# Three streamed weight blocks beside each attention item instead of two, in a GLA and NSA transformer layer

**Profiler page.** How to read it: one execution, slowest core, us unless ns; L and a number is a source line. 1 busy time by engine, 2 the same in 40 slices (tenths; PEclk the granted TensorE clock), 3 DMA queues, 4 the chain that set the end, 5 groups by cost and what they waited for, 6 DMA issues and landing times.

```text
span 846.9 us, 9538 instructions; the slowest of 8 cores (766.1 to 846.9 us)
## 1 busy us (share of the span) xinstructions
PE 764.8 (90%) x4156; PEld 393.8 (47%) x4156; DVE 202.4 (24%) x309; ACT 144.3 (17%) x213; POOL 243.8 (29%) x235
## 2 busy tenths in 40 slices
PE   6899999999999999999999999987877777877875
PEld 4875756666766665556344333322222223422221
DVE  5653662422253132332333110100000000000001
ACT  4622442121111121322232000200000000000000
POOL 6623443433233333442211222222112112122100
PEclk8999999999999999999999999999999999999999
DMA  8999999988879999999998999999999999999994
GB/s 246 403 415 415 366 387 387 397 329 322 349 255 370 402 357 384 399 426 426 431 402 328 386 430 430 431 431 431 430 430 430 430 431 432 430 431 431 430 431 176
DMA packets 34468, 331.29 MB, mean 391 GB/s; under 512 B 4085, under 2 KB 4213, under 8 KB 5754
## 3 DMA queue, kind: packets, MB, share of 16 engines
q0 software_dynamic: 31824, 321.93, 92.4%
q1 hardware_dynamic: 2458, 7.70, 2.6%
q10 hardware_dynamic: 144, 1.05, 0.5%
HBM read 330.13 MB, written 0.52 MB: 390 GB/s over the span
## 4 chain that ended last, share of the span: by engine, by line
PE 62%; DMA 34%; DVE 1%; ACT 1%; issue 1%; SPq 0%; DVEq 0%; POOLq 0%; ACTq 0%
PE bank L588 32%; DMA double<-wpairs,row_index 32%; PE bank L618 15%; PE bank L610 5%; PE bank L722 2%; PE bank L633 2%; DMA ring<-wstream,row_index 1%; PE bank L785 1%; PE bank L760 1%; DMA row_index<-rows 1%; PE bank L532 1%; PE bank L770 0%; PE bank L708 0%; PE bank L782 0%; PE bank L680 0%
## 5 line engine op out<-in xcount | busy, mean ns | idle before, releaser
L474 POOL DMA_INDIRECT ring<-wstream,row_index x135 | 146.6, 1086 | 233.8 <-PE bank L618 128.1
L588 PE MATMUL bank<-double,f_T 128*64 128x512 f32 (+1 forms) x768 | 161.0, 562 | 38.6 <-DMA double<-wpairs,row_index 38.6
L494 POOL DMA_INDIRECT double<-wpairs,row_index x86 | 85.4, 993 | 321.8 <-PE bank L588 257.9
L588 PE MATMUL bank<-ring,h_own_T 128*64 128x512 f32 x576 | 128.7, 596 | 0.0
L588 PEld LDWEIGHTS bank<-double,f_T 128*64 128x64 f32 x768 | 53.7, 136 | 141.3 <-issue 88.8
L618 PE MATMUL bank<-h_hi,w_hi 128*128 128x256 f32 x384 | 112.9, 294 | 7.1 <-DVE ring_lo L1279 7.1
L1279 DVE TENSOR_TENSOR ring_lo<-ring,w_hi 128x1024 fp32r<-128x1024 f32 x64 | 78.0, 1225 | 155.8 <-ACT w_hi L972 155.8
L618 PE MATMUL bank<-h_lo,w_hi 128*128 128x256 f32 x384 | 110.2, 287 | 0.0
L618 PE MATMUL bank<-h_hi,ring_lo 128*128 128x256 f32 x384 | 110.1, 287 | 0.0
L972 ACT ACTIVATE w_hi<-ring 128x1024 fp32r<-128x1024 f32 x64 | 67.4, 1057 | 237.8 <-PE bank L618 183.9
L588 PE MATMUL bank<-double,act_T 128*64 128x512 f32 x352 | 82.1, 609 | 24.0 <-DMA double<-wpairs,row_index 23.9
(11 more groups left out here) (182 smaller groups left out, 558.2 us busy)
## 6 DMA issues: line engine op xcount, KB each, us to landing
ring<-wstream,row_index POOLq DMA_INDIRECT x135, 9.7
x_T<-x_rows SPq DMA_DIRECT2D x4, 512.0 KB, 5.1
h_tok<-x_all SPq DMA_DIRECT2D x2, 1024.0 KB, 13.0
double<-wpairs,row_index POOLq DMA_INDIRECT x86, 38.7
ring<-wstream ACTq DMA_DIRECT2D x1, 1024.0 KB, 8.0
h_own_T<-own_rows SPq DMA_DIRECT2D x1, 512.0 KB, 11.1
ws<-wsmall SPq DMA_DIRECT2D x1, 512.0 KB, 17.4
w_gate_sb<-w_gate SPq DMA_DIRECT2D x1, 512.0 KB, 20.6
```

Source lines behind the costliest of these rows:

```text
L474: nc.gpsimd.indirect_dma_start(ring[PLACES[n][0]][:, :], None, stream_rows, bass.IndirectOffsetOnAxis(ap=row_index[:, 0:1], axis=0), eleme ...
L494: nc.gpsimd.indirect_dma_start(double[d][:, :], None, pair_rows, bass.IndirectOffsetOnAxis(ap=row_index[:, 0:1], axis=0), element_offset=m ...
L588: end = nc.tensor.matmul(acc_of(name)[j * T:(j + 1) * T, 0:width], stationary(name, k, j), w[:, i * width:(i + 1) * width], start=k == 0 a ...
```

**Timings so far.**

| | before |
|---|---|
| median of 3 runs | 849.16 us (848.32 to 849.28) |
| profiled execution, own time | 848.66 us |
| its span, slowest core (3) | 846.9 us |
| other working cores (1, 5, 7) | 846.7, 846.6, 846.8 us |
| cores on zeros | 766.1 to 767.7 us |
| TensorE busy | 764.8 us, 90% |
| ScalarE, VectorE, GpSimd busy | 144.3, 202.4, 243.8 us |
| DMA moved | 331.29 MB, mean 391 GB/s |
| TensorE waited for a pair of blocks, whole span | 62.6 us, 56 times, the longest 2.5 us |

**Task.**

```python
def rms_norm(x, g):
    xf = x.astype(jnp.float32)
    y = xf * lax.rsqrt(jnp.mean(xf * xf, axis=-1, keepdims=True) + RMS_EPS)
    return (y * g.astype(jnp.float32)).astype(x.dtype)
...
def nsa_mixer(q, kv, gate_logits, pe_k, w_ck1, w_ck2, pe_v, w_cv1, w_cv2):
    ...
    def block(i):
        ...
        s_c = jnp.einsum('bhgqd,bhcd->bhgqc', qb, k_cmp)
        p_c = masked_softmax(s_c, cmp_end[None, :] <= t[:, None])
        o_c = jnp.einsum('bhgqc,bhcd->bhgqd', p_c, v_cmp)
        ...
        p_s = masked_softmax(s_s, valid_sel)
        o_s = jnp.einsum('bhgqm,bhqmd->bhgqd', p_s, v_sel.reshape(B, Hk, Q, top_n * SLC_BLOCK, hd))
        ...
        p_w = masked_softmax(s_w, valid_w)
        o_w = jnp.einsum('bhgqk,bhkd->bhgqd', p_w, v_win)
        ...
        return gb[0] * o_c + gb[1] * o_s + gb[2] * o_w
...
def reference(x, g_mix, w_in, w_gla_gate, b_gla_gate, g_gla_out, pe_cmp_k, w_cmp_k1, w_cmp_k2,
              pe_cmp_v, w_cmp_v1, w_cmp_v2, w_proj_gla, w_proj_nsa, w_out, g_ffn,
              w_ffn_gate, w_ffn_up, w_ffn_down, g_final):
    ...
        h = rms_norm(x, g_mix[l])
        z = h @ w_in[l]
        gq, gk, gv, gr, glr, nq, nkv, ngate, mgate = jnp.split(z, split_points, axis=-1)
        o_gla = gla_mixer(gq, gk, gv, gr, glr, w_gla_gate[l], b_gla_gate[l], g_gla_out[l])
        o_nsa = nsa_mixer(nq, nkv, ngate, pe_cmp_k[l], w_cmp_k1[l], w_cmp_k2[l],
                          pe_cmp_v[l], w_cmp_v1[l], w_cmp_v2[l])
        gate_a, gate_b = jnp.split(jax.nn.sigmoid(mgate), 2, axis=-1)
        merged = gate_a * (o_gla @ w_proj_gla[l]) + gate_b * (o_nsa @ w_proj_nsa[l])
        x = x + merged @ w_out[l]
        h = rms_norm(x, g_ffn[l])
        x = x + (jax.nn.silu(h @ w_ffn_gate[l]) * (h @ w_ffn_up[l])) @ w_ffn_down[l]
    return rms_norm(x, g_final)
```

**Patch.** The number of own blocks beside each item goes from two to three. The 18 blocks that were there do not suffice for this, so the first six blocks of pnsa0 join them: with two ahead of the first item, items 0 to 6 have three blocks each (one ahead of the transposes, two behind them) and item 7 has one, ahead of its transposes. The rest of pnsa0, its blocks 6 and 7, follows the items. VectorE's gating of pgla0, which empties the accumulator that pnsa0 takes, moves from behind item 5 to behind item 3. The order of the blocks in the stream, the buffers and the number of instructions stay.

```diff
--- before.py
+++ after.py
@@ -108,7 +108,7 @@
 BUSY, OWN_STEPS = 4, 86
 OWN_BUSY, OWN_CMP = 58, 16
 WARM = 4
-NSA_LEAD, NSA_EACH = 1, 2
+NSA_LEAD, NSA_EACH, AHEAD = 1, 3, 6
 CMP_BLOCKS = 2 * CMP_LEN * CMP_HIDDEN // SB
 CMP_FROM = 20
 
@@ -838,7 +838,7 @@
                     after_step[s]()
 
 
-            between = iter(range(OWN_STEPS, OWN.index(("pnsa0", 0))))
+            between = iter(range(OWN_STEPS, OWN.index(("pnsa0", AHEAD))))
 
             def own_blocks(count):
                 for o in itertools.islice(between, count):
@@ -856,8 +856,8 @@
                 nsa_outputs(i)
             own_blocks(len(OWN))
 
-            def own_unit(name, hooks={}):
-                for b in range(UNIT_BLOCKS[name]):
+            def own_unit(name, hooks={}, first=0):
+                for b in range(first, UNIT_BLOCKS[name]):
                     own_block(OWN.index((name, b)))
                     if b in hooks:
                         hooks[b]()
@@ -888,7 +888,7 @@
                 for u in range(U):
                     take_gains(f"g_fin{u}", 1 + u)
 
-            own_unit("pnsa0")
+            own_unit("pnsa0", first=AHEAD)
             own_unit("pnsa1", {2: merged_transposed(0)})
             own_unit("wout0", {1: merged_transposed(1)})
             own_unit("wout1", {2: x1_transposed(0)})
@@ -1544,7 +1544,7 @@
                 if i + 1 < ITEMS:
                     nsa_maxima(i + 1)
                 nsa_store(i)
-                if i == ITEMS // 2 + 1:
+                if i == ITEMS // 2 - 1:
                     gate_gla(0)
             gate_gla(1)
             for u in range(U):
```

**Predicted.** The prediction took the kernel as bound by its weight stream behind the items and by TensorE among them. Nothing is removed; an earlier limiting release gives a sum of -2.2 us, so 847.0 us, range 845.7 to 848.9 us.

**Effect.** Change in run time: -0.55%.

| | before | after |
|---|---|---|
| median of 18 runs | 850.05 us | 845.21 us |
| ratio, 95% interval | | 0.9945 (0.9934 to 0.9956) |
| span of the profiled execution, slowest core (3) | 846.9 us | 844.6 us |
| spans of the other working cores (1, 5, 7) | 846.7, 846.6, 846.8 us | 840.7, 841.9, 842.1 us |

The change saves 0.55%, 4.7 us of 850.05 by the ratio (3.7 to 5.6). The medians are of disturbed and undisturbed runs together, the ratio of undisturbed ones.

A forecast was written before the change was run, and what follows sets the result against it.

The forecast's parts named there:

- a line of 4.87 us per pair: Among the attention items: the release latest against this line sets the stream's loss, before the change pair (18, 19) at 473.0 us.
- some 2 us were forecast: Behind the items: TensorE itself would be some 2 us later, which its surplus in the bound tail swallows.
- the price of an added block: In the attention items: the change adds a block of 1.87 us to each item.
- the forecast delay: At item 7: its start was to move from 463.6 to 476.7 us, with its one block done at 478.6.
- the gain of 2.2 to 2.3 us: Pair (24, 25), released at 485.3 us, less three pairs gives 470.7 against 473.0; the stream gains 2.2 us.
- The idle time of TensorE in item 7: Item 7's transposes and outputs, now uncovered, were to leave TensorE idle about 1.3 us, with block 24 starting at 481.9.
- the chance of 0.33 for no change: Whole kernel: 0.33 for a time within 0.2%, beside 0.62 for faster by over 0.2% and 0.05 for slower.
- The warned-of danger: Item 7's uncovered chain costs TensorE 4 us, or its late release empties the gather queue further; the kernel ends at 850 us.

**Why the direction was right and the size was half.**

**The cause.** The kernel became 0.55% faster, 4.7 us (3.7 to 5.6), because the weight stream starves less while TensorE works on the attention items. In the bound part a block of 1 MB needs 2.43 us to arrive and 1.73 us of TensorE, so the end follows the stream; what the stream loses earlier it never makes up. An attention item with two blocks kept TensorE busy for 7.56 us and released only 4.87 us worth of buffers; with three it takes 9.27 us for 7.3 us worth. On the working cores the lost stream time fell from a mean of 8.9 to 5.0 us, and GpSimd's gathers, which fetch the pairs of blocks, start 4.1 us earlier in the bound part, counted from the first of them. When 4.6 us of matmuls whose result nothing reads were put behind the items of the changed kernel, the lost time went back to 9.3 us and the time to that of the kernel before (ratio 1.000 (0.9989 to 1.0011)); the same matmuls 40 us later left the lost time at 4.9 us and kept the gain (0.9922 (0.9878 to 0.9966)).

**The mechanism was forecast.** A buffer is refilled when TensorE has released the pair in it. The prediction read the loss as set by one release, the one latest against a line of 4.87 us per pair, the stream's own pace, and placed it at blocks 18 and 19 before and 24 and 25 after, counted from the first block of the items' stage. The gathers show both places: counted from 0, gather 13 waits for blocks 18 and 19 and gather 16 for 24 and 25; the one that starts latest against the first gather and the line was gather 13 before, by 9.1 us, and is gather 16 after, by 5.3 us. That a delay of 4.6 us behind the items takes the whole gain from the changed kernel and costs the kernel before 0.1%, 0.85 us, at most 0.25%, shows that the place of the limit moved, which an argument by TensorE's busy time can't explain: TensorE does the same work in both, and is done with blocks 24 and 25 0.6 us later after the change (gather 16 starts 83.2 us behind gather 0, before 82.6 us; some 2 us were forecast).

**The step that failed is the price of an added block.** It was charged at 1.87 us, the length of a block that stands alone between two other steps in the chain of waits. A block that follows another costs 1.71 us: the row of two blocks after the change is 3.58 us, so some 0.16 us come once per row and not once per block; the item went from 7.56 to 9.27 us, and the row of 11 blocks in a streak that the prediction itself used for the bound part gives 19.03 / 11 = 1.73 us. The Trainium skill, "TensorE: Matmul & The Clock Gate", section "Wait — 56ns, not 53.3ns?", gives 215.7 ns from start to start for matmuls of 512 columns at full clock; the streak's 19.03 us / 88 = 216 ns agrees. Seven blocks were added ahead of item 7, so 7 x 0.16 = 1.1 us of the forecast delay did not exist. Another 0.3 us was in a wait of item 0 before, which is gone now that two blocks stand in front of that step; it is in the timeline of the kernel before, in the brackets:

```profile
416.73 0.48 PE L782 MATMUL bank<-pc_T,v_cmp 15*128 15x128 f32 x2 [0.32 <-ACT p_T L1102]
```

Item 7 therefore starts at 475.9 us in a trace that runs 0.7 us late from the first gather on, so at 475.2 us on the clock of the trace before, not at 476.7. With a release 1.5 us earlier the gain of 2.2 to 2.3 us becomes 3.8 us, which is what the gathers show, and 845.4 us would have been the forecast. So of the 2.5 us between the gain forecast and the 4.7 us measured, the price of the blocks accounts for 1.1 us and the wait in item 0 for 0.3. The idle time of TensorE in item 7 was forecast well: from item 7's start to block 24 it was to be 5.2 us and was 5.1, of which 1.1 us idle where 1.3 had been put. (The forecast's own terms, 1.9 us for the block, 2.2 for the other steps and 1.3 idle, add up to 5.4, a slip of 0.2 us.)

**A smaller part is beyond the line.** From 3.8 us by the latest gather to the 4.1 us by the bound gathers, and to 4.7 us by the time, 0.3 to 0.9 us are not in the rule of the one latest release. One sign of where it lies: the changed kernel with the delay behind the items has its latest gather at 9.9 us, 0.8 us above the kernel before, and yet the same time and the same start of a gather deep in the bound part (gather 60). In the kernel before, three gathers in a row (12, 13, 14) stand within 1.3 us of the limit, and in the changed kernel none stands within 1.3 us of gather 16, so the stream may have run on the edge for longer than the one release tells. That this costs the difference was not isolated; it also lies inside the interval of the ratio.

**The range was too narrow.** It ended at 845.7 us, 0.5 us above the result. It rested on three runs of the kernel before at 849.16 us; the chance of 0.33 for no change came from doubting a gain of 2.2 us, which the rows at hand, read with 1.73 us per added block, would have made 3.2.

**The warned-of danger was real, but not here.** The prediction named as the way to the other side that item 7, uncovered, costs TensorE 4 us. Item 7 without a block behind its transposes cost 1.1 us. With three blocks per item drawn from the old 18 alone and none from pnsa0, item 5 kept one block and items 6 and 7 none, and the kernel became 0.8% slower than before (ratio 1.0077 (1.0055 to 1.0099)): there TensorE waited up to 2.4 us in an item and was granted 0.64 to 0.68 of its clock over 20 us. So three early blocks alone do not help; the items at the end need theirs too, and for that there must be six more blocks among the items. The earlier gating on VectorE, the other part of the change, left the latest gather at 9.1 us and the ratio at 0.9992 (0.9953 to 1.003) when it was moved alone.

**Left open.** In the profiled execution core 3 gained only 2.3 us against 4.7 to 6.0 on the other three working cores. Its latest gather stands where theirs does (5.3 us), but its gathers in the bound part run 2 us later, and only some 0.5 us of that is in the lost stream time of the items' stage (5.4 us against a mean of 4.9); no row read here explains the rest.

**What to carry to other kernels.**

Where a stretch that is short of data follows one that is short of compute, price a move of work by the release that stands latest against the stream's own pace, and look for where that release goes; in these runs 4.6 us of compute just ahead of it cost the whole gain of 4.7 us, and the same 4.6 us 40 us further on cost nothing that could be measured. Price an added piece by a row in the place that it will have: a block in a streak, not one that stands alone. Spread filler work over all latency chains, and leave none of them bare.

**What the runs showed of the hardware.**

TensorE lost its clock in steps with short waits and no blocks between them. With three blocks per item from the old 18 alone, so that items 6 and 7 had none, TensorE was busy for 3.64 of the 5 us from 460 to 465 us (core 1), with no idle stretch over 1.0 us, and was granted 0.86 there; from 465 to 475 us it was busy for 7.1 of 10 us and granted 0.50, the lower of its two levels. The eight passes of an item's outputs then took 2.08 us in place of 1.16, just as the stream had run dry. With matmuls back to back from 475.6 us the clock was 0.77 over 475 to 480 us and 1.00 in the 5 us behind. The loss by waiting and the loss by clock came together, and the estimate from rows at full clock (2.4 us) was a third of what the latest gather moved (15.9 - 9.1 = 6.8 us).
